# Final RMSNorm per token on transposed chunks, and squares summed on GpSimd, in a decoder step

## What was changed

The final norm is made per token. VectorE multiplies each finished chunk of `h` by the norm's weight in the residual step; TensorE transposes the weighted chunks into PSUM, chunks 0 to 3 after the first tile of the second down group, chunks 4 and 5 between the products of the last tile, chunks 6 and 7 behind it. The reciprocal root is made for tokens on partitions, three columns, and is applied as a scale while the PSUM banks are copied out; `y` is stored in three transfers, by tokens. Ahead of norms 1, 2 and 3 GpSimd squares the first seven chunks and adds them up into one, ScalarE squares the eighth, and TensorE sums two chunks in place of eight. Norm 0 keeps its eight. Ln and Exp of every norm use one table set, loaded ahead, in place of a table each.

```diff
@@ -313,6 +313,9 @@
         s_h = sem("s_h_chunks")
         s_sq = sem("s_squares")
         s_ss = sem("s_sumsq_psum")
+        s_sq7 = sem("s_last_square")
+        s_hw = sem("s_final_weighted")
+        s_rT = sem("s_token_rstd")
         s_ln = sem("s_ln")
         s_rstd = sem("s_rstd")
         s_xs = sem("s_xs_chunks")
@@ -518,6 +521,10 @@
             return s_ge, STEPS[step] + 1
 
 
+        def squared(ni, c):
+
+            return KD + (2 * KD - 3) * (ni - 1) + 2 * c + 1
+
         def page(eng, table, dst, which, landed):
 
             p = eng.value_load(ptab[0:1, bass.ds(table, 1)], min_val=0, max_val=NPHYS - 1)
@@ -601,12 +608,14 @@
             sp.wait_ge(s_okv, 16 * 7)
             for n in range(first_in + 7, len(tiles)):
                 load(n)
-            for i in range(2):
-                cols = slice(512 * i, 512 * i + 512)
-                sp.wait_ge(s_y[i], 3)
-                sp.dma_start(o["y_prompt"][0].rearrange("(t p) n -> p t n", p=P)[:, :, cols], ytok[:, 0:2, cols]).then_inc(s_yout, 16)
-                sp.dma_start(o["y_sample"].rearrange("b t n -> (b t) n")[:, cols], ytok[0:NS, 2, cols]).then_inc(s_yout, 16)
-            sp.wait_ge(s_yout, 64)
+            for t in range(3):
+                for half in range(2):
+                    sp.wait_ge(s_y[half], t + 1)
+                if t < 2:
+                    sp.dma_start(o["y_prompt"][0, t * P:(t + 1) * P, :], ytok[:, t, :]).then_inc(s_yout, 16)
+                else:
+                    sp.dma_start(o["y_sample"].rearrange("b t n -> (b t) n"), ytok[0:NS, 2, :]).then_inc(s_yout, 16)
+            sp.wait_ge(s_yout, 48)
 
         @block.gpsimd
         def _(pool):
@@ -621,11 +630,20 @@
                     pool.wait_ge(s_h, KD * ni + c + 1)
                     nc.gpsimd.tensor_tensor(xs[:, c, :], h[:, c, :], h[:, c, :], ALU.mult).then_inc(s_sq, 1)
 
+            def square_sum(ni):
+
+                for c in range(KD - 1):
+                    pool.wait_ge(s_h, KD * ni + c + 1)
+                    nc.gpsimd.tensor_tensor(xs[:, c + 1, :], h[:, c, :], h[:, c, :], ALU.mult).then_inc(s_sq, 1)
+                    if c:
+                        pool.wait_ge(s_sq, squared(ni, c) - 1)
+                        nc.gpsimd.tensor_tensor(xs[:, 1, :], xs[:, 1, :], xs[:, c + 1, :], ALU.add).then_inc(s_sq, 1)
+
             square(0)
             pool.wait_ge(s_adaT, ADA_TILES)
             pool.memset(adaf[:], 0.0).then_inc(s_qz, 1)
             pool.wait_ge(s_pt, 16)
-            square(1)
+            square_sum(1)
             first_k_steps(pool, 1)
 
             pool.wait_ge(s_kvt, 3)
@@ -642,8 +660,8 @@
             pool.wait_ge(*copied(("up", 7)))
             for hh in range(HG):
                 pool.dma_start(o["gdn_sample"][0, :, hh].rearrange("b k v -> k b v"), st[hh]).then_inc(s_out, 16)
-            square(2)
-            square(3)
+            square_sum(2)
+            square_sum(3)
             pool.wait_ge(s_out, 16 * HG)
             pool.wait_ge(s_okv, 16 * 7)
 
@@ -665,6 +683,10 @@
         def sum_bank(ni):
 
             return 4 if ni else 0
+
+        def final_bank(t, half):
+
+            return (4 + t, (7, 0, 1)[t])[half]
 
         def probs(g):
 
@@ -739,6 +761,12 @@
                 pe.wait_ge(s_xl, KD * ni + k + 1)
 
             def sumsq(ni):
+                if ni:
+                    pe.wait_ge(s_sq, squared(ni, KD - 2))
+                    mm(ps[sum_bank(ni)][:, 0:TOK], ones, xs[:, 1, :], start=True, stop=False)
+                    pe.wait_ge(s_sq7, ni)
+                    mm(ps[sum_bank(ni)][:, 0:TOK], ones, xs[:, 0, :], start=False, stop=True).then_inc(s_ss, 1)
+                    return
                 for k in range(KD):
                     pe.wait_ge(s_sq, KD * ni + k + 1)
                     m = nc.tensor.matmul(ps[sum_bank(ni)][:, 0:TOK], ones, xs[:, k, :], start=(k == 0), stop=(k == KD - 1))
@@ -762,6 +790,14 @@
                                                    t == 0 and f == 0, t == 2 and f == n - 1)
                             if t == 2:
                                 m.then_inc(s_sub, 1)
+                                if l and g and i == 1:
+                                    final_T(4, (0, 1))
+                                if l and g and i == 2:
+                                    final_T(5, (0, 1, 2))
+                                    final_T(4, (2,))
+                        if l and g and t == 0:
+                            for c in range(4):
+                                final_T(c, (0, 1, 2))
                         if t < 2:
                             m.then_inc(s_dpart, 1)
                         if l == 0 and g == 0 and t == 0:
@@ -772,6 +808,21 @@
                         elif l == 0 and g == 0:
                             ada_T(17, 1, bank=3)
                             pe.wait_ge(s_modr, ADA_TILES)
+
+            def final_T(c, toks):
+
+                pe.wait_ge(s_hw, max(c + 1, 4))
+                for t in toks:
+                    n = P if t < 2 else NS
+                    T(ps[final_bank(t, c // 4)][0:n, (c % 4) * P:(c % 4 + 1) * P], hn[:, c, t * P:t * P + n], P)
+
+            def token_sums():
+
+                for t in range(3):
+                    for slot in (1, 0):
+                        at = slot * TOK + t * P
+                        m = mm(ps[2][:, t:t + 1], xsf[:, at:at + P], ones[:, 0:1], start=slot == 1, stop=slot == 0)
+                return m
 
             def tile(t):
                 n = number[t]
@@ -1174,14 +1225,11 @@
             down(1)
 
 
-            sumsq(3)
-            for q in range(6):
-                t, half = q % 3, q // 3
-                pe.wait_ge(s_hn, KD * 3 + 4 * half + 4)
-                n = P if t < 2 else NS
-                for c in range(4):
-                    m = T(ps[1 + q][0:n, c * P:(c + 1) * P], hn[:, 4 * half + c, t * P:t * P + n], P)
-                m.then_inc(s_yT, 1)
+            final_T(6, (0, 1, 2))
+            final_T(7, (0, 1, 2))
+            pe.wait_ge(s_sq, squared(3, KD - 2))
+            pe.wait_ge(s_sq7, 3)
+            token_sums().then_inc(s_yT, 1)
 
         @block.scalar
         def _(act):
@@ -1223,7 +1271,9 @@
 
             def norm(ni):
 
-                fn(pab[:, 3:4], eps[0:8, :], ACT.Ln)
+                act.preload_act_table_set("natural_log_exp_and_others")
+                if ni:
+                    last_square(ni)
                 act.wait_ge(s_ss, ni + 1)
                 fn(rstd[:, :], ps[sum_bank(ni)][:, 0:TOK], ACT.Ln, scale=1.0 / D, bias=eps[:, 0:1]).then_inc(s_ln, 1)
                 act.wait_ge(s_ln, ni + 1)
@@ -1235,6 +1285,11 @@
                             round_quarters(0, (c // 2,))
                         act.wait_ge(s_xs, KD * ni + c + 1)
                         fn(hnR[:, c, 0:SEQ], xs[:, c, 0:SEQ], ACT.Identity, bias=sh[:, c, 0:1]).then_inc(s_hn, 1)
+
+            def last_square(ni):
+
+                act.wait_ge(s_h, KD * ni + KD)
+                fn(xs[:, 0, :], h[:, KD - 1, :], ACT.Square).then_inc(s_sq7, 1)
 
             def ada_copy(j, odd):
                 act.wait_ge(s_adamm, j + 1)
@@ -1432,11 +1487,16 @@
                     gate_silu(1, i * 8 + (7 + 2 * k), 1)
             for u in range(S1ST + UP_TILES + 1, len(split)):
                 round_quarters(u, range(4))
-            norm(3)
-            for t in range(0, 6, 2):
-                act.wait_ge(s_yT, t + 1)
-                n = NS if t % 3 == 2 else P
-                nc.scalar.copy(ytok[0:n, t % 3, 512 * (t // 3):512 * (t // 3) + 512], ps[1 + t][0:n, :]).then_inc(s_y[t // 3], 1)
+            act.preload_act_table_set("natural_log_exp_and_others")
+            last_square(3)
+            act.wait_ge(s_yT, 1)
+            fn(rstd[:, 0:3], ps[2][:, 0:3], ACT.Ln, scale=1.0 / D, bias=eps[:, 0:1]).then_inc(s_ln, 1)
+            act.wait_ge(s_ln, 4)
+            fn(rstd[:, 0:3], rstd[:, 0:3], ACT.Exp, scale=-0.5).then_inc(s_rT, 1)
+            act.wait_ge(s_rT, 1)
+            for t in range(3):
+                n = NS if t == 2 else P
+                fn(ytok[0:n, t, 512:1024], ps[final_bank(t, 1)][0:n, :], ACT.Copy, scale=rstd[0:n, t:t + 1]).then_inc(s_y[1], 1)
 
         @block.vector
         def _(dve):
@@ -1493,10 +1553,6 @@
                                         coef[:, :, 1:NR].unsqueeze(3).to_broadcast([P, KD, NB, NT]), ALU.mult))
                     v.sem_inc(s_smp, 1)
                 dve.wait_ge(s_rstd, ni + 1)
-                if ni == 3:
-                    for c in range(KD):
-                        v.scalar_tensor_tensor(hn[:, c, :], h[:, c, :], nw[:, 24 + c:25 + c], rstd[:, :], ALU.mult, ALU.mult).then_inc(s_hn, 1)
-                    return
 
                 def smp4(x):
                     return x[:, :, SEQ:TOK].rearrange("p c (b t) -> p c b t", b=NB)
@@ -1562,6 +1618,9 @@
                     own(v.tensor_tensor(samp[:, m % 2], bt(b[:, SEQ:TOK]), gt[:, m, 1:NR].unsqueeze(2).to_broadcast([P, NB, NT]), ALU.mult))
```

(12 more changed lines are left out.)

## The program it belongs to

```python
def rmsnorm(x, w):
    xf = x.astype(jnp.float32)
    y = xf * lax.rsqrt(jnp.mean(xf * xf, axis=-1, keepdims=True) + EPS)
    return (y * w.astype(jnp.float32)).astype(x.dtype)

def swiglu(x, w_up, w_down):
    gate, up = jnp.split(x @ w_up, 2, axis=-1)
    return (jax.nn.silu(gate) * up) @ w_down

    # trunk_layer
    h = x + 0.5 * g1 * swiglu(rmsnorm(x, norm_w[0]) * (1 + sc1) + sh1, ffn_up[0], ffn_down[0])
    mix_out, *state = mixing(rmsnorm(h, norm_w[1]) * (1 + sc2) + sh2)
    h = h + g2 * mix_out
    h = h + 0.5 * g3 * swiglu(rmsnorm(h, norm_w[2]) * (1 + sc3) + sh3, ffn_up[1], ffn_down[1])
    # reference
    y_prompt = rmsnorm(hp, final_norm_w)
    y_sample = rmsnorm(hs, final_norm_w)
```

## Baseline

| | before |
|---|---|
| median of three runs | 960.38 us (958.53 to 960.48) |
| the profiled execution's span | 961.2 us |
| TensorE matmul busy | 885.5 us (92%) |
| VectorE busy | 503.5 us (52%) |
| ScalarE busy | 316.2 us (33%) |
| GpSimd busy | 101.1 us (11%) |
| TensorE's share of the chain that ended last | 84% |
| mean granted TensorE clock | 0.964 |

### One profiled run, no edit

The page is one execution under the profiler, slowest core; times in us unless marked ns, Lnnn a source line. Parts: engine busy times, 40 slices in busy tenths (PEclk is TensorE's granted clock), DMA queues, the critical chain, the costliest instruction groups (busy, mean ns, idle before and its releaser), DMA issues.

```text
span 961.2 us, 18054 instructions
## 1 busy us (share of the span) xinstructions
PE 885.5 (92%) x6658; PEld 746.0 (78%) x6658; DVE 503.5 (52%) x978; ACT 316.2 (33%) x503; POOL 101.1 (11%) x182
## 2 busy tenths in 40 slices
PE   4689999999998999989999968899897999999996
PEld 2378898988898898876656534666777999999995
DVE  1335545445353747546666565657446555554433
ACT  1423333333323434544333611000225333333311
POOL 2000000000011000122222232330110000000011
PEclk9879999999999899999999988999998999999998
DMA  9949897877655241357768699997390555443301
GB/s 306 371 145 381 281 311 247 310 252 273 243 206 204 85 151 49 131 187 254 261 213 274 212 325 328 325 322 281 99 341 9 175 176 176 163 147 130 130 1 50
DMA packets 122464, 204.78 MB, mean 213 GB/s; under 512 B 7564, under 2 KB 56998, under 8 KB 122274
## 3 DMA queue, kind: packets, MB, share of 16 engines
q1 hardware_dynamic: 105280, 163.08, 49.6%
q0 software_dynamic: 11648, 38.45, 11.7%
q10 hardware_dynamic: 5474, 2.39, 1.0%
HBM read 199.01 MB, written 4.88 MB: 212 GB/s over the span
## 4 chain that ended last, share of the span: by engine, by line
PE 84%; DVE 6%; DMA 4%; ACT 2%; issue 2%; ACTq 1%; POOLq 0%; SPq 0%; POOL 0%; DVEq 0%
PE bank L714 18%; PE bank L715 18%; PE bank L716 18%; PE bank L678 8%; PE bank L925 3%; PE bank L1161 3%; PE bank L696 3%; PE bank L965 2%; DMA wring<-in_w_ada 2%; PE bank L744 2%; DMA kv<-in_cache_v 1%; DVE wring_rounded L1482 1%; ACTq L1410 1%; PE bank L1110 1%; DMA region<-in_state_conv 1%
## 5 line engine op out<-in xcount | busy, mean ns | idle before, releaser
L714 PE MATMUL bank<-hn_rounded,kv_rounded 128*128 128x288 f32 x928 | 281.8, 304 | 21.0 <-DVE xs_rounded L1526 10.6
L715 PE MATMUL bank<-xs_rounded,kv_rounded 128*128 128x288 f32 x928 | 277.3, 299 | 0.0
L716 PE MATMUL bank<-hn_rounded,wring_rounded 128*128 128x288 f32 x928 | 276.3, 298 | 0.0
L1482 DVE TENSOR_TENSOR wring_rounded<-wring,kv_rounded 128x1024 fp32r<-128x1024 f32 (+1 forms) x164 | 187.6, 1194 | 73.0 <-ACT kv_rounded L1222 72.9
L1222 ACT CAST kv_rounded<-wring 128x1024 fp32r<-128x1024 f32 (+1 forms) x164 | 158.7, 1027 | 162.9 <-PE bank L716 114.6
L714 PEld LDWEIGHTS bank<-hn_rounded,kv_rounded 128*128 128x128 f32 x928 | 176.8, 190 | 33.1 <-issue 13.8
L716 PEld LDWEIGHTS bank<-hn_rounded,wring_rounded 128*128 128x128 f32 x928 | 178.1, 192 | 0.0
L715 PEld LDWEIGHTS bank<-xs_rounded,kv_rounded 128*128 128x128 f32 x928 | 177.9, 192 | 0.0
L714 PE MATMUL bank<-region_rounded,kv_rounded 128*128 128x288 f32 x352 | 104.6, 297 | 0.8 <-DVE modT L1471 0.8
L715 PE MATMUL bank<-region_rounded,kv_rounded 128*128 128x288 f32 x352 | 103.8, 295 | 0.0
L716 PE MATMUL bank<-region_rounded,wring_rounded 128*128 128x288 f32 x352 | 103.5, 294 | 0.0
(11 more groups left out here) (256 smaller groups left out, 979.9 us busy)
## 6 DMA issues: line engine op xcount, KB each, us to landing
wring<-in_ffn_up SPq DMA_DIRECT2D x44, 1024.0 KB, 7.7
wring<-in_w_ada SPq DMA_DIRECT2D x36, 1024.0 KB, 10.7
wring<-in_ffn_down SPq DMA_DIRECT2D x16, 1024.0 KB, 7.3
kv<-in_cache_v SPq DMA_DIRECT2D x64, 256.0 KB, 4.7
kv<-in_cache_v POOLq DMA_DIRECT2D x64, 256.0 KB, 4.9
wring<-in_w_in SPq DMA_DIRECT2D x14, 1024.0 KB, 6.8
kv<-in_cache_k SPq DMA_DIRECT2D x44, 256.0 KB, 4.4
kv<-in_cache_k POOLq DMA_DIRECT2D x44, 256.0 KB, 4.6
```

The costliest lines, as they stand in the source:

```text
L714: nc.tensor.matmul(out, hi, rhs_hi, start=start, stop=False)
L715: nc.tensor.matmul(out, hi, rhs_lo, start=False, stop=False)
L716: return nc.tensor.matmul(out, lo, rhs_hi, start=False, stop=stop)
L1482: v.tensor_tensor(wringR[:, slot, c, :], wring[:, slot, c, :], whiR[:, u % 2, c, :], ALU.subtract).then_inc(s_wlo, 1)
```

## Timing with the edit

Run time went down by 1.3%.

The changed kernel takes 949.32 us (median of four runs, 947.50 to 952.21) against 960.43 us for the kernel before (median of four, 958.53 to 964.48). The ratio is 0.9873 with a 95% interval of 0.9847 to 0.9899: faster by about 1.3%.

The account below looks back on a forecast made before the run. TensorE was taken to set the time through the last down product, then a dependent chain. Gains of 3.1 us at the end, 3.1, 2.3 and 0.6 in norms 2, 1 and 0 sum to 9.1, giving 951.5 us (948.0 to 955.5).

Parts of the forecast that it names:

- Norms 1 and 2: Before the two FFNs: table load of 1.28 us gone and Ln starting earlier, 2.3 us and 3.1 us in all.
- norm 0: First norm: only about 0.6 us of the table load gained, since VectorE's own work ends at 41.75.
- GpSimd's chain: Squares and sums at 0.67 us each: end at 720.5 in norm 2, near 307.1 in norm 1.
- VectorE's preparation: In norm 0, VectorE's own work ending at 41.75, which leaves only about 0.6 us of the load to gain.
- The transposes put into the product: 18 transposes inside the last down product, which has no gap, put back 4.0 us at 0.22 us each.
- The token sums: In the final norm, 12 short passes at about 0.19 us each by their weight loads, 2.3 us.
- The rest of the end: After the last product: Ln and Exp 0.5 us, three copies per engine 2.1, stores 3.6.
- The wait for chunk 7: At the end, chunk 7 of h is still ready near 944.3, as before.
- the last three transposes: At the end, three transposes following the multiplication of chunk 7 by the weight, 0.7 us.
- the weighting: At the end, multiplying chunk 7 of h by the norm's weight, about 0.3 us.
- The way to a slower time: Transposes disturb or hold TensorE (0.8 us each) and GpSimd's sums lag: 10.4 and 2.8 us back, near 964 us; slower 0.02.

## Looking back

### Why the prediction was right, and where its terms were off

The forecast was 951.5 us, 9.1 us less by its sum, in a range of 948.0 to 955.5. Measured were 949.32 us, 11.1 us less than the kernel before, with a ratio of 0.9873 (0.9847 to 0.9899). Direction and range held, and the mechanism was as told; two terms of the sum were mis-sized, both too dear.

**The main cause of the outcome.** Two waits behind TensorE's products were cut: the wait for the sums and the table load in every norm, and the wait for the reciprocal root ahead of the final transposes. The touched stretches give 0.43, 2.23 and 3.04 us in norms 0, 1 and 2, and 8.43 us at the end, less 2.33 us for transposes put into the last down product: 11.8 us. With the shorter sums and the one table set alone the kernel gained 8.7 us by the same stretches, ratio 0.9912 (0.9885 to 0.9939), 3.14 us of it in the final norm. With the per-token final norm alone, which has the shorter sums and the one table set too, it gained 6.3 us, ratio 0.9943 (0.9924 to 0.9962). So nearly three quarters of the gain comes from sums and tables, and the per-token form adds 3.1 us.

**Norms 1 and 2: right, norm 0 a little high.** The prediction took 0.6, 2.3 and 3.1 us from the load of 1.28 us that stood between Ln and Exp, GpSimd's chain and VectorE's preparation; measured were 0.43, 2.23 and 3.04. In norm 0 it let VectorE go on the moment its preparation ended, where 0.15 us of idle time stayed. In norm 1, Ln started 0.95 us sooner behind the product (4.21 to 3.26 us) and the load was gone. In norm 2 it was 1.76 us (3.92 to 2.16 us) and the load. The Trainium skill, in "ScalarE: Activation LUTs", section "Table sets: the hidden batching unit", says that Ln followed by Exp needs one load from the set that holds both. The traces agree: one load ahead of the norm, none between the two. The same section puts a load at about 2.7 us; here each took 1.28 us, Exp began 1.31 us after Ln's end with the load between them (norm 2) and 0.04 us after it without, and the measurement decides.

**The transposes put into the product: right mechanism, wrong size.** The prediction charged 18 transposes at 0.22 us each, 4.0 us, from the 24 that took 5.35 us in the kernel before. They cost 2.1 to 2.3 us. The 5.35 us had been run behind 4.19 us in which TensorE was idle, at a granted clock of 0.51, the level of 1.2 GHz; the stream of the product runs at 1.00, the level of 2.4 GHz. When that idle gap was filled with eight products that nobody reads, the same 24 transposes had a granted clock of 1.00 and took 3.24 us with their waits, and the kernel became faster by a ratio of 0.9970 (0.9950 to 0.9990) though it did more. The Trainium skill, in "TensorE: Matmul & The Clock Gate", section "What's actually happening", says that the throttled level is the resting one and activity releases it; the clock of 0.51 behind the idle gap and of 1.00 behind the filled one agree with that.

**The token sums: over-priced.** The prediction took 0.19 us for each of twelve short passes, the length of a weight load, 2.3 us in all. They took 1.25 us on the chain, 0.10 us each: a weight load's row overlaps the ones next to it, so its length is not its price. The distance between two starts would have told it: in the stream of the product, weight loads of 0.19 us and matmuls of 0.29 us each begin every 0.13 us. Rows of the kernel before:

```profile
914.86 0.29 PE L714 MATMUL bank<-region_rounded,kv_rounded 128*128 128x288 f32 x1
914.86 0.19 PEld L715 LDWEIGHTS bank<-region_rounded,kv_rounded 128*128 128x128 f32 x1
914.99 0.29 PE L715 MATMUL bank<-region_rounded,kv_rounded 128*128 128x288 f32 x1
914.99 0.19 PEld L716 LDWEIGHTS bank<-region_rounded,wring_rounded 128*128 128x128 f32 x1
```

**The rest of the end: right.** The wait for chunk 7, Ln and Exp on three columns (0.5 us), the copies (2.06 us for three, 2.1 foreseen) and the stores (3.60 us, 3.6 foreseen) came as forecast. The end stretch fell by 8.4 us where 7.1 was forecast: 1.05 us of that is the token sums and 0.15 us the last three transposes (0.55 us, 0.7 foreseen); another 0.2 us is a slip of addition, as the forecast's terms from 944.3 make 950.2 and not 950.4; and the weighting took 0.1 us more than foreseen. The product rose by 2.3 us where 4.0 was forecast. With 0.3 us less in the norms, these differences are the 2.7 us between the sum of 9.1 us and the 11.8 us of the stretches.

**The way to a slower time did not come.** Transposes between the split products did not hold TensorE for VectorE by more than 0.1 us. GpSimd's additions took 0.8 us each where 0.67 was foreseen, but its sums set the time only in norm 1, where chunks came in a burst: TensorE waited 1.70 us for them there, about as long as the forecast allowed. But the place inside the product was no gain either. With all 24 transposes behind the product, the product was 2.52 us shorter and the end 0.77 us longer, since 18 of them partly fill the 0.98 us in which TensorE otherwise waits for the last weighted chunk. That kernel's ratio is 0.9864 (0.9828 to 0.9900), which does not tell it from the whole change's 0.9873; only the stretches show the 1.7 us.

### What to carry to other kernels

Price moved work by rows from the stretch it moves to, not the one it leaves: TensorE's rows behind an idle gap may be at half the clock, and the distance between starts, not a row's length, is what one of its pipelined instructions costs. A scale that commutes with a transpose or a product should be applied last, while the result is copied out, so that the long work does not wait for the short reduction. And in a chain of dependent steps, look for the table load between two functions that one set holds.

### What the runs showed of the hardware

Transposes alone brought TensorE's clock back. In the kernel before, the granted clock had fallen to 0.50 in the idle gap; TensorE then ran nothing but the 24 transposes, and at their end the clock was 1.00 again (columns as in the windows above: length, busy time of each engine, PEclk, DMA share, GB/s):

```profile
951.49:956.60 5.11, 5.11 (x24) 4.46 (x24) 3.05 (x6) 1.71 (x3) 0.00 (x0) 0.50 0.14 55
956.80:957.50 0.70, 0.04 (x1) 0.00 (x0) 0.62 (x1) 0.00 (x0) 0.00 (x0) 1.00 0.98 319
```

VectorE's multiplication of one chunk by a column of weights (128x288 in fp32) took 0.37 us when GpSimd was idle (chunk 7) and 0.88 us each of the seven times that GpSimd was squaring at that moment. Rows of the changed kernel, VectorE, then GpSimd:

```profile
936.88 0.88 DVE L1623 TENSOR_SCALAR hn<-h,pvec 128x288 f32<-128x288 f32 x1
939.71 0.37 DVE L1623 TENSOR_SCALAR hn<-h,pvec 128x288 f32<-128x288 f32 x1
...
936.92 0.67 POOL L637 TENSOR_TENSOR xs<-h 128x288 f32<-128x288 f32 x1 [1.05 <-DVE h L1620]
```

The 0.67 us of the square is what it takes in the kernel before too, so in these pairs only VectorE's side shows a loss. The Trainium skill, in "VectorE: DVE Perf Modes", section "Mode 2×_2P — use both read ports for one tensor", says that an fp32 operation with one tensor source can run at twice the rate by both read ports. The Trainium skill, in "GPSIMD Engine Reference", section "Specifications", says that GpSimd shares its SBUF interfaces with VectorE and contends with it in such a mode. The two lengths agree with that. A product of two tensors on VectorE shows the same: in norm 2 the same instruction took 0.84 us beside GpSimd's square of the last chunk, and 0.42 us in the changed kernel, where ScalarE makes that square and GpSimd is idle. First the kernel before, then the changed one:

```profile
721.02 0.67 POOL L622 TENSOR_TENSOR xs<-h 128x288 f32<-128x288 f32 x1 [1.27 <-DVE h L1564]
721.12 0.84 DVE L1492 TENSOR_TENSOR hn<-h,coef 128x256 f32<-128x256 f32 x1
...
717.25 0.42 DVE L1552 TENSOR_TENSOR hn<-h,coef 128x256 f32<-128x256 f32 x1
```

It cost nothing at the end of this kernel: chunk 7, the only one on the chain, is weighted while GpSimd is idle.

GpSimd's sum of two different chunks took 0.79 to 0.81 us in 16 of 18 rows, where its square of one took 0.66 to 0.67 us, also with VectorE idle. The two longer sums, 0.87 and 1.66 us, ran beside VectorE operations of two tensors that took 0.90 us and more.
